# Expert output summed over all tiles in eight PSUM banks, with the first inputs of the V pass loaded in the U pass

## What was changed

Each of the 8 feature blocks has a PSUM bank of its own, in which all 32 groups accumulate. VectorE adds to xT once, after the last group. The sums of the last gathered rows stand ahead of these adds. The transposed rows of block 0 are added in the last group, in banks 0 and 1 after they were emptied, those of block 1 in banks 2 and 3; y_tok becomes two buffers, the second in the place of a hidden buffer. The first two loads of gates and hidden values are issued in the third group from the end of the U pass (FIRST_IN = 29) and no longer in the last.

```diff
-ROWS_AT = 1
+FIRST_IN = NTG - 3
 def sums_due(n):
-    return NSG if n == NTG - 1 else 0 if n <= ROWS_AT else int((n - 1) * 1.07)
+    return NSG if n == NTG - 1 else max(int((n - 1) * 1.07), 0)
...
-        y_tok = take((D,))
+        y_tok = [take((D,)), h_buf[0].rearrange("p a b -> p (a b)")[:, 0:D]]
...
-                    if j == NTG - 1:
+                    sp.wait_ge(m_gelu, (n0 + j + 1) * TG)
+                    sp.dma_start(hidden[l][j], h_buf[b].rearrange("p e t -> p (e t)")).then_inc(h_out[b], 16)
+                    if j == FIRST_IN:
                         for c in range(2):
                             sp.wait_ge(g_out[c], 16 * (NB // 2) * (l + 1))
                             apart(sp)
                         for i in range(2):
                             load_gates(i)
                             load_hidden(i)
-                    sp.wait_ge(m_gelu, (n0 + j + 1) * TG)
-                    sp.dma_start(hidden[l][j], h_buf[b].rearrange("p e t -> p (e t)")).then_inc(h_out[b], 16)
...
                     for d in range(KT):
-                        if n * KT + d > 3:
-                            pe.wait_ge(m_acc, n * KT + d - 3)
                         for e in range(TG):
-                            last = mm(PS[:, d % 4, 0:DENSE], V[b][:, e, d * 128:(d + 1) * 128], W[b][:, e, :],
-                                      start=(e == 0), stop=(e == TG - 1))
+                            last = mm(PS[:, d, 0:DENSE], V[b][:, e, d * 128:(d + 1) * 128], W[b][:, e, :],
+                                      start=(i == 0 and e == 0), stop=(i == NTG - 1 and e == TG - 1), skip_group_check=True)
                         last.then_inc(m_y, 1)
+                        if i == NTG - 1 and d == 4:
+                            feature_rows(0)
                 def feature_rows(a):
...
-                    if n > 0:
-                        pe.wait_ge(y_add, 2 * n)
+                    pe.wait_ge(m_acc, KT * l + 2 * a + 2)
                     for k in range(KT):
-                        last = pe.transpose(PS[:, 4 + 3 * (k // 4), ...], y_tok[:, k * 128:(k + 1) * 128], ident)
+                        last = pe.transpose(PS[:, 2 * a + k // 4, ...], y_tok[a][:, k * 128:(k + 1) * 128], ident)
...
-                def adding(i):
-                    for d in range(KT):
-                        dve.wait_ge(m_y, (l * NTG + i) * KT + d + 1)
-                        X = xT[:, d, T - DENSE:T]
-                        tt(X, X, PS[:, d % 4, 0:DENSE], ALU.add).then_inc(m_acc, 1)
+                def adding(d):
+                    dve.wait_ge(m_y, (l * NTG + NTG - 1) * KT + d + 1)
+                    X = xT[:, d, T - DENSE:T]
+                    tt(X, X, PS[:, d, 0:DENSE], ALU.add).then_inc(m_acc, 1)
...
                 for i in range(NTG):
                     if i + 1 < NTG:
                         gating(i + 1)
-                    adding(i)
-                    if i == ROWS_AT + 1:
-                        add_rows(0)
                     while summed < sums_due(i):
                         weighted_sum(summed)
                         summed += 1
+                for d in range(KT):
+                    adding(d)
+                    if d == 4:
+                        add_rows(0)
                 add_rows(1)
```

More of the change, by code:

```diff
@@ L455, in _ @@
                 if l > 0:
-                    pool.wait_ge(m_acc, l * NTG * KT)
+                    pool.wait_ge(m_acc, l * KT)
                     pool.wait_ge(y_add, 4 * l)
@@ L916, in feature_rows @@
                     pe.wait_ge(e_sum, (n + 1) * SLOTS)
-                    if n > 0:
-                        pe.wait_ge(y_add, 2 * n)
+                    pe.wait_ge(m_acc, KT * l + 2 * a + 2)
                     for k in range(KT):
-                        last = pe.transpose(PS[:, 4 + 3 * (k // 4), (k % 4) * TT:(k % 4 + 1) * TT], y_tok[:, k * 128:(k + 1) * 128], ident)
+                        last = pe.transpose(PS[:, 2 * a + k // 4, (k % 4) * TT:(k % 4 + 1) * TT], y_tok[a][:, k * 128:(k + 1) * 128], ident)
                     last.then_inc(y_tp, 1)
@@ L924, in _ @@
                     results(i)
-                    if i == ROWS_AT:
-                        feature_rows(0)
                 feature_rows(1)
@@ L952, in _ @@
                     act.wait_ge(y_add, 4 * l)
-                norm(2 * l, m_acc, (l * NTG - 1) * KT)
+                norm(2 * l, m_acc, (l - 1) * KT)
                 act.wait_ge(pj, tile0 + 1)
@@ L1158, in _ @@
             act.wait_ge(y_add, 4 * DEPTH)
-            norm(2 * DEPTH, m_acc, (DEPTH * NTG - 1) * KT)
+            norm(2 * DEPTH, m_acc, (DEPTH - 1) * KT)
             for b in range(RING):
@@ L1535, in add_row @@
                     if s == 0:
-                        if 2 * l + a > 0:
-                            dve.wait_ge(y_tp, 2 * l + a)
-                        ts(y_tok, row_buf[b], cf[:, a, s:s + 1], None, ALU.mult).then_inc(e_sum, 1)
+                        if l > 0:
+                            dve.wait_ge(y_tp, 2 * l)
+                        ts(y_tok[a], row_buf[b], cf[:, a, s:s + 1], None, ALU.mult).then_inc(e_sum, 1)
                     else:
                         dve.wait_ge(e_sum, g)
-                        stt(y_tok, row_buf[b], cf[:, a, s:s + 1], y_tok, ALU.mult, ALU.add).then_inc(e_sum, 1)
+                        stt(y_tok[a], row_buf[b], cf[:, a, s:s + 1], y_tok[a], ALU.mult, ALU.add).then_inc(e_sum, 1)
                 def weigh(s):
@@ L1595, in add_rows @@
                         X = xT[:, 4 * i:4 * i + 4, a * TT:(a + 1) * TT]
-                        tt(X, X, PS[:, 4 + 3 * i, :].rearrange("p (k c) -> p k c", c=TT), ALU.add).then_inc(y_add, 1)
+                        tt(X, X, PS[:, 2 * a + i, :].rearrange("p (k c) -> p k c", c=TT), ALU.add).then_inc(y_add, 1)
                 own.restart()
@@ L1609, in _ @@
                         summed += 1
+                for d in range(KT):
+                    adding(d)
+                    if d == 4:
+                        add_rows(0)
                 add_rows(1)
-                dve.wait_ge(m_acc, KT * NTG * (l + 1))
+                dve.wait_ge(m_acc, KT * (l + 1))
                 dve.wait_ge(y_add, 4 * (l + 1))
```

## The computation

```python
def block(xb):
    ...   # top-k: idx, gate (tokens x 128)
    act = gelu(einsum('td,ted->te', xb, u_tab[idx]))
    return einsum('te,ted->td', gate * act, v_tab[idx])
...
x = x + peer_ffn(rmsnorm(x, n2), wq, keys, u_tab, v_tab)
```

## Baseline

| | |
|---|---|
| median of 3 runs | 4379.08 us (4376.9 to 4392.37) |
| span of the profiled execution | 4385.2 us |
| TensorE busy | 4052.1 us, 92% |
| VectorE busy | 2883.7 us, 66% |
| GpSimd busy | 1678.6 us, 38% |
| V pass matmuls (L909), both layers | 943.5 us busy, 109.4 us idle before them |
| V pass adds (L1579), both layers | 202.9 us busy, x512 |

### Profiler output for the unedited kernel

The page is one execution under the profiler, slowest core; times in us unless marked ns, Lnnn a source line. Parts: engine busy times, 40 slices in busy tenths (PEclk is TensorE's granted clock), DMA queues, the critical chain, the costliest instruction groups (busy, mean ns, idle before and its releaser), DMA issues. The chain is left out here.

```text
span 4385.2 us, 47443 instructions
## 1 busy us (share of the span) xinstructions
PE 4052.1 (92%) x17030; PEld 3035.9 (69%) x17030; DVE 2883.7 (66%) x5990; ACT 648.7 (15%) x1103; POOL 1678.6 (38%) x1926
## 2 busy tenths in 40 slices
PE   8999788999999997989899998799999999899897
PEld 6877677855556656777678777688555566487775
DVE  4742464399999973666557425644999999556665
ACT  1200430111113310000012014201111133100000
POOL 2421114423334444555434211243233344445652
PEclk9988889999999999999999878999999999999998
DMA  6964229968888997999779532499788899979994
GB/s 251 346 219 136 77 82 319 339 247 308 307 302 313 373 398 275 345 332 344 262 254 346 182 125 62 136 321 315 267 309 298 291 347 372 393 278 341 334 348 180
DMA packets 399148, 1213.75 MB, mean 277 GB/s; under 512 B 43024, under 2 KB 125040, under 8 KB 398320
## 3 DMA queue, kind: packets, MB, share of 16 engines
q0 software_dynamic: 202880, 689.81, 44.4%
q1 hardware_dynamic: 142128, 474.39, 29.8%
q10 hardware_dynamic: 53952, 47.19, 3.2%
HBM read 974.27 MB, written 236.97 MB: 276 GB/s over the span
## 5 line engine op out<-in xcount | busy, mean ns | idle before, releaser
L866 PE MATMUL PS<-hT,AR 128*128 128x392 f32 x4096 | 1374.5, 496 | 12.2 <-ACT AR L1106 8.1
L866 PEld LDWEIGHTS PS<-hT,AR 128*128 128x128 f32 x4096 | 778.5, 192 | 570.1 <-issue 17.2
L909 PE MATMUL PS<-AR 128*128 128x264 f32 x4096 | 943.5, 392 | 109.4 <-DVE xT L1579 73.0
L909 PEld LDWEIGHTS PS<-AR 128*128 128x128 f32 x4096 | 784.0, 193 | 268.7 <-DVE xT L1579 97.1
L644 PE MATMUL PS<-hT,ring 128*128 128x260 f32 x3840 | 899.3, 399 | 14.9 <-DVE hT L1173 10.2
L644 PEld LDWEIGHTS PS<-hT,ring 128*128 128x128 f32 x3840 | 763.0, 199 | 143.9 <-issue 11.8
L1196 DVE STREAM_TRANSPOSE AR<-AR 128x1024 f32<-128x1024 f32 x240 | 293.6, 1237 | 468.4 <-DMA AR<-u_tab 319.6
L564 POOL DMA_INDIRECT AR<-v_tab,AR x312 | 351.1, 1125 | 645.2 <-DVE AR L1541 552.7
L1579 DVE TENSOR_TENSOR xT<-xT,PS 128x264 f32<-128x264 f32 x512 | 202.9, 425 | 357.8 <-PE PS L909 357.8
L1541 DVE SCALAR_TENSOR_TENSOR AR<-AR 128x1024 f32<-128x1024 f32 x308 | 395.1, 1283 | 20.0 <-DMA AR<-v_tab,AR 2.8
L564 POOL DMA_INDIRECT ring<-v_tab,AR x200 | 228.4, 1142 | 439.1 <-DVE AR L1541 412.9
(11 more groups left out here) (268 smaller groups left out, 3590.2 us busy)
## 6 DMA issues: line engine op xcount, KB each, us to landing
AR<-u_tab SPq DMA_DIRECT2D x64, 2048.0 KB, 12.9
AR<-v_tab SPq DMA_DIRECT2D x64, 2048.0 KB, 13.0
AR<-u_tab POOLq DMA_DIRECT2D x248, 512.0 KB, 6.4
u_rows<-AR POOLq DMA_DIRECT2D x448, 256.0 KB, 6.2
ring<-w SPq DMA_DIRECT2D x152, 512.0 KB, 6.3
hidden<-AR SPq DMA_DIRECT2D x64, 784.0 KB, 15.1
gates<-AR ACTq DMA_DIRECT2D x12, 2816.0 KB, 33.8
AR<-gates SPq DMA_DIRECT2D x64, 528.0 KB, 13.6
```

Source lines behind the costliest of these rows:

```text
L866: last = mm(PS[:, i % 4, 0:SIDE], U[j % 2][:, e, k, :], hT[:, k, T - SIDE:T], start=(k == 0), stop=(k == KT - 1))
L909: last = mm(PS[:, d % 4, 0:DENSE], V[b][:, e, d * 128:(d + 1) * 128], W[b][:, e, :], start=(e == 0), stop=(e == TG - 1))
```

## A guess before measuring

The prediction took TensorE as the V pass's limit by a narrow margin, with the DMA close behind. Savings of 15 + 20 + 10 = 45 us a layer, 90 us in all, gave 4289 us, range 4258 to 4332.

## Measured

Run time went down by 2.5%.

The changed kernel takes 4269.88 us (4266.35 to 4273.1) against 4379.2 us before: ratio 0.9746, 95% interval 0.973 to 0.9762, 109.3 us less (medians of four runs each). Its profiled execution spans 4267.2 us, that of before 4385.2 us.

What follows compares the result with a forecast made beforehand.

Steps and rivals of the forecast that it cites:

- The middle of the pass: Steady V pass: no matmul waits for a group's add; 20 of 32 us a layer saved, some groups waiting for DMA.
- The start: Start of the V pass: loads two groups earlier arrive in time; of 19.4 us wait about 4 stay, 15 us saved.
- The tail: End of the V pass: 6.1 us wait before the last transposes and the last group's 5 us go; 10 us saved.
- The way to the slower side: Loads moved into the full U pass delay its gathers and U tiles, V pass stays DMA-paced: about 4390 us; slower 0.02.

## Review

### Why the prediction was right in its size and wrong in two of its terms

**What the time came from.** The kernel went from 4379.2 to 4269.9 us, 109 us less, where 90 us were forecast. The main cause is that TensorE no longer waits for a PSUM bank. Before, it had four banks, 7.1 us of work, and VectorE left its adds for 7.3 us in a usual group and for 12.9 us in one where eight gathered rows fell due. With every add kept but six banks in turn in place of four, the kernel took 4312.6 us, 67.8 us less, and TensorE's wait for adds fell from 36.8 to 3.4 us in the first V pass. With accumulation over all groups in eight banks and no early loads it took 4276.5 us, 103.9 us less. That VectorE has 496 adds fewer to make is not what counts in the steady pass.

**The middle of the pass was undersized.** The forecast kept only 20 of 32 us of waits a layer, since it took the DMA, at a share of 0.95 and 348 GB/s, for a brake that would bite near 1.0. That step failed. The measured share went to 1.00 and 1.01 with 375 and 385 GB/s, single waits for V tiles were 1.6 us at most, and all of them after the start came to 4 us. From the first to the last V matmul of layer 1 it took 508.3 us before (1666.8 to 2175.1) and 469.3 us after (1658.1 to 2127.4): 39 us saved. The U pass of the same profile already showed 1.04 and 406 GB/s, so the room could have been read there. The Trainium skill, "DMA: Bandwidth & Descriptors", section "Measured (HBM→SBUF, 128 partitions, SWDGE, issued from GpSimd)", gives 425 GB/s for a load of 16 MB by a single core; this case's 375 to 406 GB/s, made up of 2 MB tiles, gathers and stores, lie below that, and no run here shows a load of that size.

The second half of this miss is the group time. 14.51 us was taken for the length of a group without a break, but it was the length of a group that had waited once. Without any wait a group takes 14.24 us, so each of the 29 waits of a layer cost 0.27 us more than its idle time. The long wait of 6.26 us also cost a slow group, 17.22 us: the granted clock was 0.60 and 0.71 in the 5 us stretches from 1940 to 1950 us.

**The start was oversized.** The forecast was 15 us a layer saved, because gates and hidden values would be there and V0, the first V tile, had always been requested a group ahead. The second part of that is what failed. The early loads wait on SyncE for the last gate store, issued at 1567.6 us and finished about 1630 us, and V0's load stands behind that wait and behind the four early loads in the same program. Its request moved from 1622.07 to 1632.55 us, and its landing took 25.3 us and not 14.5. So TensorE still stood for 13.4 us where it had stood for 19.4, and its granted clock fell to 0.50, which made the first 178 matmul records 2.6 us longer (42.2 us, against 39.6 at the steady pace). With the early loads alone in the kernel before, the V passes became 6.3 and 8.8 us shorter. With V0's load issued ahead of that wait and of the early loads, the kernel took 4243.7 us, 26 us less than the changed one, and the wait at the start was 1.5 us; that is the gain that the forecast had counted, which the change itself doesn't take.

**The tail was about right.** Forecast 10 us a layer: the wait before the last transposes and that of the last group. From the end of the last V matmul to the first square of the norm it took 9.4 us before and 2.2 us after, 7.2 us less, and the last group's wait fell from 4.9 to 3.0 us, together 9.1 us. The wait of the last group before, and after, where it stands ahead of the transposes of block 0:

```profile
2165.74 9.35 PE L909 MATMUL PS<-AR 128*128 128x264 f32 x32 [4.88 <-DVE xT L1579]
```

```profile
2119.28 1.07 PE L919 MATMUL PS<-C,AR 128*128 128x128 f32 x8 [2.97 <-DVE xT L1575]
```

**The way to the slower side** was that loads moved into the full U pass would hold it up. The last gelu of layer 1 stands at 1647.4 us before and 1644.7 us after: no such cost is seen.

Forecast 15 + 20 + 10 = 45 us a layer; measured in layer 1, 6.0 at the start, 39.0 in the middle (the last group's 1.9 us among them) and 7.2 at the end, 52.2 us. The start gave 9 us less than forecast, and the middle without the last group 17 us more (37.1 in place of 20). That the sum came near was in part luck: the two errors had opposite signs, and the smaller one hid a part of the larger.

### What to carry to other kernels

Where one engine empties PSUM and does other work between, compare its longest absence with the number of free banks times the time of one bank: here 7.3 us against 7.1 us cost about a microsecond in most of the 64 groups, and two more banks did most of what a rewrite to full accumulation did. When a load is moved earlier, look at what stands behind its wait in the same queue: a load that waits 17 us for a store holds back all that follows, and V0, issued just behind four such loads, also took 25.3 us to land in place of 14.5. The one that matters should be issued ahead of it. A DMA share of 0.95 in a stretch that TensorE paces is no proof of a limit; look for a stretch of the same kernel in which the DMA runs free.

### What the runs showed of the hardware

- TensorE's granted clock (1.00 is its level of 2.4 GHz, 0.50 that of 1.2 GHz, and what lies between is a mean over both) stayed at 1.00 in the stretches whose waits were 0.7 to 1.1 us in each group of 15 us. After the wait of 6.26 us it was at 0.60 in the 5 us from 1940 us and 0.71 in the next 5 us. With six banks it was at 0.73 and 0.93 in the two 5 us stretches from 1925 us, around and after the wait of 2.70 us. The Trainium skill, "TensorE: Matmul & The Clock Gate", section "A second HAM failure mode: psum-queue depth-cycling", tells of a clock that swings where TensorE idles briefly between groups that turn through banks. Here the waits of about 1 us did not do it, though they came in nearly every group, and single waits of 2.70 and 6.26 us did. The stretches of the kernel before, of the one with six banks, and of the kernel after at the start of the V pass, where TensorE had stood for 13.44 us:

```profile
1935.00:1940.00 5.00, 1.09 (x5) 0.57 (x4) 4.62 (x5) 0.00 (x0) 4.08 (x4) 1.00 1.02 407
1940.00:1945.00 5.00, 2.65 (x6) 2.14 (x7) 3.31 (x9) 0.00 (x0) 3.78 (x5) 0.60 0.83 264
1945.00:1950.00 5.00, 5.00 (x17) 3.99 (x17) 0.86 (x2) 0.00 (x0) 3.78 (x5) 0.71 0.82 299
```

```profile
1925.00:1930.00 5.00, 2.30 (x6) 1.82 (x6) 4.41 (x11) 0.00 (x0) 3.78 (x5) 0.73 1.00 363
1930.00:1935.00 5.00, 5.00 (x22) 4.19 (x22) 2.21 (x4) 0.00 (x0) 3.78 (x5) 0.93 0.92 306
```

```profile
1655.00:1660.00 5.00, 1.90 (x5) 1.52 (x6) 0.00 (x0) 0.00 (x0) 0.00 (x0) 0.50 1.02 420
1660.00:1665.00 5.00, 5.00 (x18) 4.06 (x17) 0.00 (x0) 0.00 (x0) 0.00 (x0) 0.72 1.03 413
```

- A gate store of 2816 KB took 22.2 to 62.5 us to land, median 34.0 us, beside the full load traffic of the U pass; the slowest time is what the early loads of layer 1 met (the gate store entry of the kernel after):

```profile
DMA to landing us min/median/max: 22.2/34.0/62.5
```

- V tiles landed sooner (11.9 and not 13.0 us, medians) in the kernel that moved more bytes per microsecond, but a single one took 25.3 us: V0, issued just behind four other loads.
